# A decoder step on eight cores: low halves moved to VectorE, thin S5 products, and memory attention in narrower tiles

### Which function is being tuned?

```python
h = rmsnorm(x, g_mix); q, k, v, u = split(h @ w_in)           # 4 x 512 columns
o_sb  = stick_breaking(q, k, v)                                # 8 heads x 64, causal
# S5: 32 groups x 16 channels, one complex state of 64 a group
b_bar = ((lam_bar - 1) / lam)[..., None] * bmat
hs    = scan(lam_bar, b_bar @ u); y = (cmat @ hs).real + d_skip * u
o_ssm = gelu(y) * sigmoid(gelu(y) @ w_glu + b_glu)
x = x + concat(rmsnorm(o_sb), rmsnorm(o_ssm)) @ w_out
# cross-attention: 4 heads x 256, 256 memory tokens (other memory for a sample)
mk, mv = rmsnorm(mem) @ w_mk, rmsnorm(mem) @ w_mv
s = (rmsnorm(x) @ w_mq) . mk / 16; x = x + (softmax(s) @ mv) @ w_mo
# gated MLP of 2816 with a causal width-3 convolution on the gate
x = x + (gelu(conv(h @ w_gate)) * (h @ w_up)) @ w_down; y = rmsnorm(x, g_final)
```

### What was edited?

GpSimd makes no low halves any more; VectorE makes all of them, at places chosen in its list. The S5 products are made with 16 columns (a thin product of 128x256), and ScalarE spreads `bmat` and `cmat` to thin form beforehand and places each thin product in its two quarter blocks afterwards; the rest of those blocks is zeroed once. TensorE's list takes the lag kernel before the turning of the weights, and the fourth key projection before both. In the memory attention the 64 own queries of two heads stand side by side in one bank, the halo and sample queries of four heads in tiles of 32 columns; the softmax works on three tiles instead of four heads. The sample's outputs are made as rows and turned; the others in 64-column tiles. Some memsets and one small load move.

```diff
@@ -554,22 +575,9 @@
         def _(pool):
             order = Order(pool, pool_order)
 
-            def low(n):
-
-                pool.wait_ge(hi_done, SPLIT.index(n) + 2)
-                hi, lo = w_pair(n)
-                nc.gpsimd.tensor_tensor(lo, raw(n), hi.bitcast(F32), ALU.subtract).then_inc(pool_lo, 1)
-
             nc.gpsimd.memset(acc[:, :], 0.0).then_inc(acc_zeroed, 1)
-            nc.gpsimd.memset(mt, 0.0).then_inc(s5_zeroed, 1)
-
...
@@ -592,16 +602,15 @@
                     nc.gpsimd.indirect_dma_start(
                         out=pages[:, SBW * t:SBW * (t + 1)], out_offset=None, in_=rows,
                         in_offset=bass.IndirectOffsetOnAxis(ap=row_ids[:, t:t + 1], axis=0)).then_inc(pages_loaded, 16)
-            for n in range(N_MK, N_MK + 2):
-                low(n)
+
+            pool.wait_ge(q_made, CH)
+            nc.gpsimd.memset(yT[:, :, S - 1:S], 0.0)
+            nc.gpsimd.memset(y_flat[:, AT * S:], 0.0).then_inc(y_padded, 1)
 
             pool.wait_ge(y_done, 1)
-            nc.gpsimd.memset(qm, 0.0).then_inc(qm_zeroed, 1)
-            for tail in (om_flat[:, KT * S:], probT_flat[:, 2 * MH * S:]):
-                ins = nc.gpsimd.memset(tail, 0.0)
-            ins.then_inc(tails_zeroed, 1)
-            for n in SPLIT[SPLIT.index(N_MK) + 2:SPLIT.index(FF_AT["down", 0])]:
-                low(n)
+            nc.gpsimd.memset(q_zero, 0.0).then_inc(qm_zeroed, 1)
+            nc.gpsimd.memset(om_flat[:, KT * S:], 0.0)
+            nc.gpsimd.memset(om[:, :, S - 1:S], 0.0).then_inc(tails_zeroed, 1)
 
 
         @block.tensor
...
@@ -669,10 +678,14 @@
 
             def turn_weights(g):
                 b, wt = g // 2, (wtre, wtim)[g % 2]
-                if g >= 4:
-                    pe.wait_ge(w2_copied, g - 1)
+                if g == 2:
+                    pe.wait_ge(slot_read, 7)
+                if g == 4:
+                    pe.wait_ge(sample_read, 1)
+                if g >= 5:
+                    pe.wait_ge(w2_copied, g - 2)
                 for r in range(4):
-                    ins = pe.transpose(aux[:, wt_bank(g), P * r:P * (r + 1)],
+                    ins = pe.transpose(wt_bank(g)[:, P * r:P * (r + 1)],
                                        wt[:, 4 * b + r].rearrange("p j g -> p (j g)"), ident)
                 ins.then_inc(wt_turned, 1)
 
@@ -686,7 +699,7 @@
 
             def lag_kernel():
 
-                pe.wait_ge(w2_copied, 8)
+                pe.wait_ge(wt_built, CH)
                 for a in range(AT):
                     for term, wt in enumerate((wtre, wtim)):
                         for q in range(4):
@@ -717,7 +730,7 @@
             def spread_sample():
 
                 pe.wait_ge(u2_act, 1)
-                pe.wait_ge(w2_copied, 8)
+                pe.wait_ge(rc_copied, 1)
                 pe.matmul(aux[:, 3, :], ones, sample_diag, start=True, stop=True).then_inc(u_spread, 1)
 
 
@@ -727,7 +740,7 @@
                 pe.wait_ge(slot_read, N_V + pair - 1)
                 if n == N_V:
 
-                    pe.wait_ge(sample_read, 1)
+                    pe.wait_ge(w2_copied, 8)
                 for j in range(4):
...
@@ -924,35 +938,56 @@
                           skip_group_check=True).then_inc(done, 1)
 
 
-            def memory_scores(h):
-                bank = aux[0:S, h // 2, MT * (h % 2):MT * (h % 2 + 1)]
+            def memory_scores(pair):
+                for dd in range(2):
+                    for e in range(2):
+                        f = 2 * (2 * pair + e) + dd
+                        ins = pe.matmul(aux[OWN * e:OWN * (e + 1), 0, MT * pair:MT * (pair + 1)], q_own[:, f, :],
+                                        mkT[:, f, :], start=(dd == 0), stop=(dd == 1), skip_group_check=True)
+                ins.then_inc(s_done, 1)
+
+            def rest_scores():
+
                 for o, keys in enumerate((mkT, kmem_s)):
                     for dd in range(2):
-                        f = 2 * h + dd
-                        ins = pe.matmul(bank, qm[:, o, f, :], keys[:, f, :], start=(o + dd == 0),
-                                        stop=(o + dd == 2), skip_group_check=True)
-                ins.then_inc(s_done, 1)
-
-            def turn_probabilities(h):
-                pe.wait_ge(p_ready, h + 1)
+                        for h in range(MH):
+                            f = 2 * h + dd
+                            ins = pe.matmul(aux[group(h), 1, 0:MT], q_rest[:, o, f, :], keys[:, f, :],
+                                            start=(o + dd == 0), stop=(o + dd == 2), skip_group_check=True)
+                ins.then_inc(rest_done, 1)
+
+            def turn_probabilities(i):
+                pe.wait_ge(p_ready, i + 1)
+                if i == 2:
+                    pe.wait_ge(mv_read, 3)
                 for t in range(2):
-                    ins = pe.transpose(pj[:, turn_bank(h), S * t:S * (t + 1)], prob[:, h, P * t:P * (t + 1)],
-                                       ident[0:S, 0:S])
+                    ins = pe.transpose(turned(i)[:, P * t:P * (t + 1)], prob[:, i, P * t:P * (t + 1)], ident)
                 ins.then_inc(pt_done, 1)
+
+            def sample_outputs():
+                for t in range(2):
+                    for h in range(MH):
+                        ins = pe.matmul(aux[GP * h:GP * h + 1, 1, 0:MT], probT[:, h, t, SMP:SMP + 1],
+                                        vmem_s[:, t, MT * h:MT * (h + 1)], start=(t == 0), stop=(t == 1),
+                                        skip_group_check=True)
+                ins.then_inc(rows_done, 1)
+
+            def turn_sample_rows():
+                pe.wait_ge(rows_copied, 1)
+                for dd in range(2):
+                    ins = pe.transpose(aux[:, 0, P * dd:P * (dd + 1)], sample_rows[:, P * dd:P * (dd + 1)], ident)
+                ins.then_inc(rows_turned, 1)
 
             def memory_outputs(h):
 
                 for dd in range(2):
                     f = 2 * h + dd
                     for t in range(2):
-                        at_ = S * (2 * h + t)
-                        pe.matmul(aux[:, 2 + f // 4, place(f)], mv[:, t, P * f:P * (f + 1)],
-                                  probT_flat[:, at_:at_ + NW], start=(t == 0), stop=(t == 1), skip_group_check=True)
-                    for t in range(2):
-                        at_ = S * (2 * h + t) + SMP
-                        ins = pe.matmul(aux[:, f // 4, place(f)], vmem_s[:, t, P * f:P * (f + 1)],
-                                        probT_flat[:, at_:at_ + NW], start=(t == 0), stop=(t == 1),
-                                        skip_group_check=True)
+                        for r in range(0, P, STRIP):
+                            at_ = P * f + r
+                            ins = pe.matmul(aux[r:r + STRIP, 2 + f // 4, place(f)][:, 0:SMP],
+                                            mv[:, t, at_:at_ + STRIP], probT[:, h, t, 0:SMP], start=(t == 0),
+                                            stop=(t == 1), skip_group_check=True)
                 ins.then_inc(om_done, 1)
 
             def residual_rows():
@@ -986,23 +1021,21 @@
             column_scales()
             project(N_K + 1)
             project(N_K + 2)
-            pe.wait_ge(wt_built, 1)
-            pe.wait_ge(rc_copied, 1)
+            spread_sample()
+            project(N_K + 3)
+            lag_kernel()
             for g in range(4):
                 turn_weights(g)
             chunk_states(0)
             for g in range(4, 8):
                 turn_weights(g)
-            spread_sample()
-            lag_kernel()
-            project(N_K + 3)
+            value_block(N_V)
             chunk_states(1)
-            value_block(N_V)
             turn_kernel()
+            value_block(N_V + 1)
             chunk_states(2)
-            value_block(N_V + 1)
+            value_block(N_V + 2)
             chunk_states(3)
-            value_block(N_V + 2)
             value_block(N_V + 3)
 
...
@@ -1055,20 +1088,22 @@
             memory_values(2, 1)
             pe.wait_ge(mq_read, 2)
             pe.wait_ge(caches_loaded, 32)
-            for h in range(MH):
-                memory_scores(h)
+            memory_scores(0)
+            memory_scores(1)
+            rest_scores()
             memory_values(3, 0)
             memory_values(3, 1)
-            for h in range(MH):
-
-                if h >= 2:
-                    pe.wait_ge(mv_read, h + 1)
-                turn_probabilities(h)
-            pe.wait_ge(pt_copied, MH)
+            for i in range(3):
+                turn_probabilities(i)
+            pe.wait_ge(pt_copied, 3)
+            sample_outputs()
+            pe.wait_ge(mv_read, 4)
             for h in range(MH):
                 memory_outputs(h)
-
-            pe.wait_ge(om_read, 2)
+                if h == 1:
+                    turn_sample_rows()
+
+            pe.wait_ge(om_read, 3)
...
@@ -1153,6 +1196,18 @@
             order.done(ins)
             high(4)
```

(184 more changed lines are left out.)

108 lines of the change are left out of this document (68 added, 40 removed).

### What does the profiler show before the change?

One profiled execution on the slowest core, in us unless ns is written; L12 is line 12 of the kernel. 1 busy time (PEld: TensorE's weight loads), 2 busy tenths in 40 slices (PEclk: granted clock), 3 DMA queues, 4 the chain that ended last, 5 costly groups with the idle time before them and its releaser, 6 DMA issues.

```text
span 357.2 us, 9250 instructions; the slowest of 8 cores (353.9 to 357.2 us)
## 1 busy us (share of the span) xinstructions
PE 322.6 (90%) x3974; PEld 286.3 (80%) x3974; DVE 216.8 (61%) x537; ACT 148.6 (42%) x292; POOL 69.1 (19%) x49
## 2 busy tenths in 40 slices
PE   6899996899959978989999999999998998899972
PEld 5879996799949967979999999789986776676751
DVE  2799599499999995752542021220175776566763
ACT  5787636511371455564452012121064444144333
POOL 3010522202244142662521125000000000000000
PEclk9699998999969999999999999999999999899998
DMA  7992037311209289737993999961899999999700
GB/s 178 297 308 100 23 96 237 122 56 61 59 3 268 86 242 315 185 119 214 314 315 100 302 335 333 347 236 42 247 310 339 340 342 311 314 333 340 266 6 30
DMA packets 25028, 75.63 MB, mean 212 GB/s; under 512 B 5096, under 2 KB 7288, under 8 KB 24604
## 3 DMA queue, kind: packets, MB, share of 16 engines
q1 hardware_dynamic: 24668, 74.00, 65.6%
q0 software_dynamic: 320, 1.05, 0.9%
HBM read 73.13 MB, written 0.87 MB: 207 GB/s over the span
## 4 chain that ended last, share of the span: by engine, by line
PE 59%; DVE 27%; ACT 5%; issue 3%; DMA 3%; SPq 1%; DVEq 0%
PE aux L754 14%; PE pj L754 10%; PE pj L617 6%; PE pj L618 5%; PE pj L619 5%; DMA w_raw<-in 3%; PE pj L611 3%; PE pj L612 3%; PE pj L613 3%; DVE states L1568 2%; PE aux L932 2%; DVE x_under L1657 1%; DVE states L1569 1%; DVE states L1561 1%; DVE turns L1526 1%
## 5 line engine op out<-in xcount | busy, mean ns | idle before, releaser
L561 POOL TENSOR_TENSOR w_lo<-w_raw,w_hi 128x1024 fp32r<-128x1024 f32 x17 | 41.6, 2452 | 91.5 <-ACT w_hi L1109 91.5
L611 PE MATMUL pj<-h_hi,w_hi 128*128 128x260 f32 x128 | 39.0, 305 | 6.8 <-DVE kT L1484 3.6
L1109 ACT ACTIVATE w_hi<-w_raw 128x1024 fp32r<-128x1024 f32 x25 | 26.3, 1053 | 30.9 <-PE pj L619 17.3
L612 PE MATMUL pj<-h_lo,w_hi 128*128 128x260 f32 x128 | 38.1, 298 | 0.0
L613 PE MATMUL pj<-h_hi,w_lo 128*128 128x260 f32 x128 | 38.0, 297 | 0.0
L611 PEld LDWEIGHTS pj<-h_hi,w_hi 128*128 128x128 f32 x128 | 26.1, 204 | 8.7 <-issue 5.4
L613 PEld LDWEIGHTS pj<-h_hi,w_lo 128*128 128x128 f32 x128 | 26.2, 205 | 0.0
L612 PEld LDWEIGHTS pj<-h_lo,w_hi 128*128 128x128 f32 x128 | 26.1, 204 | 0.0
L1329 ACT ACTIVATE mt_u<-mt_u 128x3 f32<-128x3 f32 x22 | 4.5, 206 | 46.8 <-DVE mt_u L1799 46.8
L619 PE MATMUL pj<-w_hi,h_lo 128*128 128x256 f32 x64 | 18.0, 281 | 0.0
L617 PE MATMUL pj<-w_hi,h_hi 128*128 128x256 f32 x64 | 18.0, 281 | 0.0
(11 more groups left out here) (386 smaller groups left out, 909.7 us busy)
## 6 DMA issues: line engine op xcount, KB each, us to landing
w_raw<-in SPq DMA_DIRECT2D x57, 512.0 KB, 9.3
h_under<-in SPq DMA_DIRECT2D x20, 512.0 KB, 13.0
x_under<-in SPq DMA_DIRECT2D x16, 512.0 KB, 12.7
spare<-in SPq DMA_DIRECT2D x10, 512.0 KB, 12.5
k_after<-in SPq DMA_DIRECT2D x8, 512.0 KB, 13.6
v_after<-in SPq DMA_DIRECT2D x8, 512.0 KB, 13.3
cmat<-in SPq DMA_DIRECT2D x6, 512.0 KB, 14.6
x<-in SPq DMA_DIRECT2D x4, 520.0 KB, 9.2
```

Of the source, the lines that this page charges most:

```text
L561: nc.gpsimd.tensor_tensor(lo, raw(n), hi.bitcast(F32), ALU.subtract).then_inc(pool_lo, 1)
L611: pe.matmul(out, s_hi, m_hi_, start=first, stop=False)
L612: pe.matmul(out, s_hi, m_lo_, start=False, stop=False)
L1109: nc.scalar.activation(w_pair(n)[0], raw(n), ACT.Copy).then_inc(hi_done, 1)
```

### How long did it take before?

| what | value |
|---|---|
| time, median of 3 runs (lowest to highest) | 358.34 us (357.71 to 358.98) |
| the profiled execution's own time | 359.4 us |
| its span, slowest core (all cores 353.9 to 357.2) | 357.2 us |
| TensorE matmul busy | 322.6 us, 90% |
| VectorE / ScalarE / GpSimd busy | 216.8 / 148.6 / 69.1 us |
| chain that ended last: TensorE, VectorE, ScalarE | 59%, 27%, 5% |
| DMA | 75.63 MB, mean 212 GB/s |

### What was predicted before the run?

VectorE was taken to set the pace from 40 to 132 us, with TensorE's own work the limit after the change. S5 10 + memory attention 6.5 - feed-forward 1.5 = 15 us off 358.3 gave 343 us, range 337 to 350.

### Did it help?

Change in run time: -5.8%.

| | kernel before | kernel after |
|---|---|---|
| time, median (lowest to highest) | 358.02 us (357.55 to 358.98), 4 runs | 339.18 us (336.05 to 358.34), 4 runs |
| ratio, 95% interval | | 0.9424 (0.9369 to 0.9478) |
| profiled execution, its span | 359.4, 357.2 us | 336.05, 334.2 us |

The three others took 336.05, 338.04 and 340.31 us. 0.9424 x 358.02 is 337.4 us. On another chip the two kernels later took 360.13 and 339.02 us.

What follows compares the result with a forecast made beforehand.

Steps and rivals of the forecast that it cites:

- VectorE gets about 22 us shorter, more than TensorE can use: S5 stage: products halved (16 us) and eight stalls removed (17 us), against added low halves (11 us); TensorE's work becomes the limit.
- of the 10.7 + 5 us I expect 9 to 11 back: S5 stage, 40 to 132 us: of TensorE's 10.7 us idle time and some 5 us from its low clock, 9 to 11 return.
- The discount for handovers to ScalarE: S5 stage: the rest of the 10.7 + 5 us goes to handovers to ScalarE, which now places the thin products.
- from 132 to 222 us no change: Between the S5 stage and 222 us, the added low halves on VectorE roughly replace the stalls, so no change.
- the 8.4 us "from the turning of the probabilities": Memory attention outputs: 64 passes, 8.4 us up to the first output block, become about 5 us, 3.4 less.
- The 1.5 us "given back": Feed-forward stage, streaming loads at 289 GB/s with a share of 0.88: 1.5 us of the gain is taken as lost there.
- The way to the other side that was named: Low halves queue on VectorE, some 17 weight blocks reach TensorE about 1 us late, no S5 gain, 362 us; slower: 0.04.

### Why was the prediction right, and where it was wrong?

The forecast was 343 us (337 to 350), faster with a chance of 0.93; the time was 339.2 us. The direction and the mechanism held. The S5 stage gave half as much again as the sum had for it, the memory attention a little more, and a loss that the sum took off for the feed-forward stage did not come. These three errors point the same way, so the time does not lie in the range by errors that cancel.

**The main cause: VectorE stood still while GpSimd made low halves, and it set the pace of the S5 stage.** In the kernel before, with all but one of GpSimd's low halves cut to 16 of 1024 columns and nothing else touched, the same 148 VectorE operations between 40 us and the end of the S5 stage took 67.5 instead of 82.7 us, and the kernel took 342.6 instead of 360.0 us. TensorE had waited for GpSimd only once in the kernel before, 1.3 us at its very start and for a memset, so it is VectorE that the narrow halves relieved. The stalls were thus worth 17 us when nobody takes the work over. In the S5 stage this alone gives as much as the whole change: TensorE begins the memory keys at 116.4 us, against 116.1 with the change and 131.0 before it (core 0). That stage gave 14.9 of the 21.4 us that the change took off core 0; the memory attention gave 7.2.

**Each of the two reliefs of VectorE pays without the other.** In the S5 stage GpSimd's low halves cost VectorE 15.2 us of waiting, and making the eight that fall there itself costs it 9.8. So moving them pays even where VectorE has its old length: with three extra reductions ahead of each thin product, which give VectorE back 14.3 us, the kernel takes 345.8 us with the low halves on VectorE and 351.7 with them on GpSimd (0.961 and 0.977 of the kernel before on the same chip). With the thin products and no extra work it takes 339.0 and 343.2 (0.941 and 0.953). The move is thus worth 4 to 6 us and the shorter products 7 to 8.5. With both undone VectorE was again busy for 83.1 of 86.3 us on one core, and TensorE idle for 10.2.

**The step "VectorE gets about 22 us shorter, more than TensorE can use" held**, at 82.7 - 62.9 = 19.8 us. Its terms were each somewhat large. A stall was put at 2.1 us throughout, eight of them at 17; they range from 0.4 to 2.2 us and came to 15.2 in all, with 0.9 us of waiting for a memset in it. The products were taken as halved, 16 us; their operations went from 0.68 to 0.42 us, which is 12.7 for 48 of them. The low halves were nine or ten, 11 us; eight fell in the stage, 9.8.

**The step that failed: "of the 10.7 + 5 us I expect 9 to 11 back"** (TensorE's idle time in the S5 stage, and what its low clock cost there). It was nearly all of it, 14.9 us on core 0. TensorE's idle time in the stage fell from 11.3 to 1.1 us, and the granted clock went from 0.94 to 1.00, which took nearly the same number of matmuls from 79.7 to 75.0 us. The price of the low clock, some 5 us, was right. The discount for handovers to ScalarE had no row behind it: ScalarE was busy for 39 of 90 us there, and took 50.6 of 74 afterwards without a wait of TensorE of over 1 us on it.

**The step "from 132 to 222 us no change" held, as two sizes that cancel.** From the first memory keys to the output projection the kernel takes 61.6 instead of 61.3 us. With the narrow low halves in the kernel before it is 58.1, so the stalls of this stage were worth 3.2 us, and the low halves on VectorE cost 3.5 against that. Two of them, 1.14 and 1.22 us, stand in the chain ahead of a block of memory keys, and TensorE waits 2.6 us there. After that wait its clock drops: from 127.4 to 130.8 us on core 0 a product starts every 0.21 instead of every 0.12 us, some 1.5 us more (the clock drops on four of the eight cores). With these low halves back on GpSimd the stage took 57.3 us.

**The memory attention came out close to the forecast**, 7.2 us instead of 6 to 7. The scores went from 6.91 to 1.88 + 1.86 us, which is 3.2 us less. The outputs were read from too late a mark: the 8.4 us "from the turning of the probabilities" begin at 238.3 us, but the first turning stands at 237.07, so that the stretch was 9.6 us. It is now 5.4 (219.64 to 225.00), near the 5 expected, which is 4.2 less instead of 3.4. Of this 0.41 us is a wait that had not been seen: the turning of the last head waited for VectorE to read the last memory values, and now nothing before the outputs does. With the old attention put back alone the kernel took 345.9 us, 6.7 to 6.9 more. That matmuls on different column tiles overlap is in the Trainium skill, "TensorE: Matmul & The Clock Gate", section "Part 3: Packing small matmuls — row/col tiling", which tells of concurrent matmuls in one array. The trace agrees: a pass of 256 columns costs 0.216 us alone, 0.118 us with two tiles and 0.058 us with four.

**The 1.5 us "given back" to loads in the feed-forward stage did not come**: it takes 110.8 us to the end instead of 110.4, with its loads at 287 instead of 288 GB/s.

Together: 14.9 - 0.3 + 7.2 - 0.4 = 21.4 us on core 0, where the forecast had 10 + 6.5 - 1.5 = 15. The way to the other side that was named, low halves coming 1 us late for each of some 17 blocks, happened once, as the wait of 2.6 us above.

### What carries over to other kernels?

An operation on GpSimd is not free just because GpSimd has time: look at VectorE's timeline for operations that end just after GpSimd's and last far longer than their like, and add that time to GpSimd's cost before calling the work off-loaded. To learn what it costs, make GpSimd's operation narrow and leave all else; that took one run here and gave 17 us. Then compare it with what VectorE would need for the same work, here 15.2 against 9.8 us in one stage.

When one engine sets the pace, count what it can lose before the next engine takes over (here TensorE's idle time plus its low clock, 16 us), and expect nearly that sum once the relief exceeds it, not the sum of the reliefs; a discount needs a row of its own.

Measure a stage by marks of one engine, the one that limits the kernel afterwards. VectorE's mark moved by 16.5 us here and TensorE's by 14.9, and the difference looked like a loss in the next stage.

### What was not expected of the hardware?

- The stall is selective. During a 2.40 us subtraction on GpSimd, VectorE's reductions of one SBUF tile kept 0.68 us, and in the kernel before an operation with one input in PSUM (`kT<-pj,rinv`, at 60.16 us under a subtraction from 59.93 to 62.37) kept 0.70 us; the next with two SBUF inputs took 2.14 us. During a memset on GpSimd, 1.81 us, an operation with two SBUF inputs kept 0.41 us.
- But one SBUF input is not always safe. In the kernel before, a small operation of one input (`cap<-cols`, 128x8, a multiply and an add) took 1.03 us on all eight cores, beside a memset of 1.00 us on GpSimd, and 0.17 us where no memset ran beside it. With the low halves back on GpSimd, two copies of 128x16 together took 2.33 us beside a subtraction.
- The wait goes both ways: GpSimd's subtraction took 4.38 instead of 2.40 us when it came 0.18 us behind a 128x2048 operation of two SBUF inputs on VectorE (2.29 us), at 42.12 us of the run with the low halves back on GpSimd.
- TensorE's clock came back whole when its waits went: 0.94 with 10.8 us of idle time in 90.5, 1.00 with 1.05 in 74.0, and 0.95 again with 10.2 in 86.3.
- The outputs of the memory attention cost 1.08 us for 32 passes of 66 columns on 64-column tiles, 0.034 us a pass, against 0.45 us for 4 passes of 96 columns on 128 columns, 0.112 us: 3.3 times. In the scores two tiles side by side gave 1.8 times; how the rest divides between fewer columns (66 for 96) and the narrower weights was not separated.
